# TensorE waits for its finished units at eight places of the feed-forward parts

## The edit

`unit` gets an argument `rest`: with it, TensorE first waits until all units before this one are finished. It is set in the first group of a section: at the fourth unit of a first input section that makes a norm (parts 1, 2 and 4), and at the first unit of an input section that makes none (the first section of part 3, whose norm is there already, and the second sections of all four parts). That is eight places; none is inside a loop.

```diff
-            def unit(u, s, kt, mh, ml, before_block=None, ring=2, behind=None, release=None):
+            def unit(u, s, kt, mh, ml, before_block=None, ring=2, behind=None, release=None, rest=False):
 
+                if rest:
+
+                    pe.wait_ge(unit_done, u)
                 pe.wait_ge(lo_ready, u + 1)
...
+                        rest = waits is not None and (s == 3 if norm else s == 0 and ring == DEEP and kt == KD)
                         if waits is not None and norm and s == 2 + late and ring > 2:
 
                             pe.wait_ge(rstd_ready, n_norm[0])
                         if waits is not None and before_unit is not None:
                             before_unit(s)
                         unit(u0 + 4 * i + s, s, kt, mh, ml, waits if s == 0 else spread if waits is not None and norm and s == 1 + late else None,
-                             ring, 2 if first_two else None)
+                             ring, 2 if first_two else None, rest=rest)
```

## What the kernel has to compute

```python
def rmsnorm(x, g):
    xf = x.astype(jnp.float32)
    y = xf * lax.rsqrt(jnp.mean(xf * xf, axis=-1, keepdims=True) + EPS) * g.astype(jnp.float32)
    return y.astype(x.dtype)

def swiglu_ffn(h, g, w_in, w_out):
    gate, up = jnp.split(rmsnorm(h, g) @ w_in, 2, axis=-1)
    return (jax.nn.silu(gate) * up) @ w_out
...
    for layer in range(DEPTH):
        h = h + 0.5 * swiglu_ffn(h, p['ffn1_g'][layer], p['ffn1_w_in'][layer], p['ffn1_w_out'][layer])
        ...
        h = h + y
        h = h + 0.5 * swiglu_ffn(h, p['ffn2_g'][layer], p['ffn2_w_in'][layer], p['ffn2_w_out'][layer])
```

## Baseline

| what | value |
|---|---|
| time, median of 3 runs (lowest to highest) | 2560.82 us (2560.78 to 2562.03) |
| profiled execution: its time, its span | 2561.19 us, 2559.5 us |
| TensorE matmul busy (PE) | 2528.0 us (99%) |
| VectorE busy, ScalarE busy | 1054.6 us (41%), 697.3 us (27%) |
| chain of work that ended last, share of TensorE | 96% (L1536: 88%) |
| granted TensorE clock, mean | 0.998 |
| matmuls in 20 us, first section, parts 1 to 4 | 152, 156, 152, 153 |
| matmuls in 20 us, second section, parts 1 to 4 | 156, 152, 156, 156 |

### One profiled run, no edit

How to read it: one execution, slowest core, us unless ns; L and a number is a source line. 1 busy time by engine, 2 the same in 40 slices (tenths; PEclk the granted TensorE clock), 3 DMA queues, 4 the chain that set the end, 5 groups by cost and what they waited for, 6 DMA issues and landing times.

```text
span 2559.5 us, 44070 instructions
## 1 busy us (share of the span) xinstructions
PE 2528.0 (99%) x18791; PEld 2458.5 (96%) x18791; DVE 1054.6 (41%) x1556; ACT 697.3 (27%) x994; POOL 338.6 (13%) x266
## 2 busy tenths in 40 slices
PE   8999999999999999999999999999999999999998
PEld 8999999989898989999999999999998789999998
DVE  4332334554545555332334343323335754332333
ACT  4221222121312232221222232212223542221221
POOL 0100113210111103100113211100121021100112
PEclk9999999999999999999999999999999999999999
DMA  5232232222223122232232442322324322232231
GB/s 151 82 103 62 83 95 83 83 79 67 87 67 94 55 71 85 88 106 59 82 95 72 140 113 82 98 75 75 91 82 117 114 76 79 82 107 58 83 96 48
DMA packets 394197, 221.71 MB, mean 87 GB/s; under 512 B 8592, under 2 KB 386544, under 8 KB 394064
## 3 DMA queue, kind: packets, MB, share of 16 engines
q1 hardware_dynamic: 389328, 205.22, 27.8%
q0 software_dynamic: 4544, 14.50, 1.7%
q10 hardware_dynamic: 192, 0.04, 0.0%
HBM read 206.01 MB, written 13.71 MB: 86 GB/s over the span
## 4 chain that ended last, share of the span: by engine, by line
PE 96%; DVE 2%; ACT 1%; DMA 0%; issue 0%; SPq 0%; POOL 0%; ACTq 0%; DVEq 0%; POOLq 0%
PE ps L1536 88%; PE ps L1914 1%; PE ps L1719 1%; PE ps L1705 1%; PE ps L1707 1%; PE ps L1706 1%; PE ps L1942 1%; PE ps L1966 1%; DVE wl L602 0%; PE ps L1819 0%; PE ps L1698 0%; DVE xl L917 0%; PE ps L1739 0%; ACT wh L597 0%; DMA xtok<-in_x_sample 0%; PE ps L1778 0%
## 5 line engine op out<-in xcount | busy, mean ns | idle before, releaser
L602 DVE TENSOR_TENSOR wl<-raw,wh 128x1024 fp32r<-128x1024 f32 (+3 forms) x352 | 446.6, 1269 | 1269.3 <-ACT wh L597 1268.9
L1536 PE MATMUL ps<-xh,wl 128*128 128x288 f32 x4000 | 861.0, 297 | 5.9 <-DVE xl L917 4.1
L1536 PE MATMUL ps<-xl,wh 128*128 128x288 f32 x4000 | 852.7, 295 | 0.0
L1536 PE MATMUL ps<-xh,wh 128*128 128x288 f32 x4000 | 852.6, 295 | 0.0
L597 ACT CAST wh<-raw 128x1024 fp32r<-128x1024 f32 (+3 forms) x352 | 375.8, 1068 | 1154.8 <-PE ps L1536 1153.6
L1536 PEld LDWEIGHTS ps<-xh,wl 128*128 128x128 f32 x4000 | 642.1, 189 | 11.9 <-DVE xl L917 4.8
L1536 PEld LDWEIGHTS ps<-xh,wh 128*128 128x128 f32 x4000 | 642.7, 189 | 0.0
L1536 PEld LDWEIGHTS ps<-xl,wh 128*128 128x128 f32 x4000 | 642.7, 189 | 0.0
L1536 PE MATMUL ps<-actl,wh 128*128 128x288 f32 x1408 | 301.1, 295 | 0.0
L1536 PE MATMUL ps<-acth,wl 128*128 128x288 f32 x1408 | 300.9, 295 | 0.0
L1536 PE MATMUL ps<-acth,wh 128*128 128x288 f32 x1408 | 299.0, 294 | 0.0
(11 more groups left out here) (247 smaller groups left out, 1641.6 us busy)
## 6 DMA issues: line engine op xcount, KB each, us to landing
raw<-in_ffn_w_in SPq DMA_DIRECT2D x176, 512.0 KB, 3.8
raw<-in_ffn_w_out SPq DMA_DIRECT2D x32, 768.0 KB, 4.8
raw<-in_ret_w_in SPq DMA_DIRECT2D x48, 512.0 KB, 3.9
raw<-in_ffn_w_out SPq DMA_DIRECT2D x32, 640.0 KB, 4.4
raw<-in_ret_w_out SPq DMA_DIRECT2D x32, 256.0 KB, 2.8
raw<-in_fox_w_kvf SPq DMA_DIRECT2D x16, 512.0 KB, 4.1
raw<-in_fox_w_q SPq DMA_DIRECT2D x8, 512.0 KB, 4.9
bias<-cum_scratch SPq DMA_DIRECT2D x16, 256.0 KB, 3.5
```

The costliest lines, as they stand in the source:

```text
L602: nc.vector.tensor_tensor(wl[:, s % SPLIT, 0:kt, :], raw[:, s, 0:kt, :], wh[:, s % SPLIT, 0:kt, :].bitcast(F32), ALU.subtract).then_inc(lo ...
L1536: mm = nc.tensor.matmul(out[:, a:z], w, x[:, a:z], start=start and n == 0, stop=stop and n == len(terms) - 1)
```

## Forecast, written ahead of the run

TensorE was taken to bound the input sections, leaving only matmul pace to change. 13 us regained, less 2 us for breaks and 1 us for units staying slow, gave 10 us gained: 2551 us, range 2542 to 2568.

## Measured

The kernel now needs 0.56% more time.

The changed kernel takes 2577.17 us (median of 5 runs, 2574.34 to 2578.0), the kernel before 2562.03 us beside it (5 runs, 2560.78 to 2564.82). The ratio is 1.0056 with a 95% interval of 1.0041 to 1.0071: slower by 0.56%, 15.1 us.

A forecast was written before the change was run, and what follows sets the result against it.

The forecast's parts named there:

- What bounds the kernel: Feed-forward input sections: TensorE always busy, no other engine ends a wait, so only the pace of matmuls can change.
- The two levels and their price: Input sections: 131.6 or 128.2 ns a matmul, 3.4 ns apart; a slow second section of 960 matmuls would regain 3.3 us.
- a restart from an empty queue settles on the fast level: Input sections behind the eight breaks: taken as likeliest, turning three slow first sections and one slow second section fast.
- the 13 us of gain: Four slow input sections turned fast: 3.4 to 3.9 us for each of three first sections, 3.3 us for one second.
- The forecast's own way to slower: Input sections: units after a break settle slow, costing 14 us plus 2 us of breaks: 2576 us; slower given 0.24.
- its 14 us for the four sections: The four fast input sections turn slow and lose 3.3 to 3.6 us each, 14 us in the way to slower.
- The price of a stop: At the eight added breaks: estimated at 0.25 us each, 2 us in all.

## Looking back

### Why the prediction was wrong

**The main cause.** In its input sections TensorE goes through its matmuls at one of two paces that hold to the section's end: 130.0 ns a matmul (the fast pattern) or 133.3 ns (the slow one). In the kernel before one of the two input sections of each part was fast; with the stops all eight were slow. The second sections of parts 1, 3 and 4 went from 124.8 to 128.09 us, and in part 2, whose first section was the fast one, both together went from 157.43 + 127.98 to 160.91 + 128.09 us. Without the stops' own share that is 3.2 us in each of the four parts, 12.7 us of the 16.1 us between the two profiled runs (the medians differ by 15.1 us). It is shown in both directions: with the stops ahead of the second sections taken away and the other four kept, all four second sections ran at 124.80 us and the kernel took 2563.59 us (ratio 0.9999, 0.9989 to 1.0009); with a stop put into them at the third unit instead they ran fast up to it and slow behind it, and the kernel took 2576.22 us.

**What bounds the kernel: right.** It was said that no other engine ends a wait in these sections and that only the pace of the matmuls can change. TensorE stayed at 99% and its busy time rose by 15.2 us, almost the whole of the 16.1 us.

**The two levels and their price: right.** 3.4 ns a matmul and about 3.3 us a section were read from the counts in 20 us, as 131.6 and 128.2 ns. The starts of the matmuls give 133.3 and 130.0 ns: the counts take in matmuls that reach over an end of the window, so both levels came out too low, but their difference of 3.3 ns hardly changes, and a second section without the stop's share differs by 3.2 us.

**The failed step: that a restart from an empty queue settles on the fast level.** It was taken as likeliest, and all of the 13 us of gain hung on it. Every restart settled on the slow one, and all input sections of the changed kernel ran slow. The trace before spoke for that: after the breaks that it has at 986 and 992 us, where other matmuls come between, the pairs went on at steps of 0.26 and 0.27 us for a whole unit, which is the slow pattern:

```profile
995.10 0.42 PE L1536 MATMUL ps<-xl,wh 128*128 128x288 f32 x2
995.37 0.43 PE L1536 MATMUL ps<-xh,wh 128*128 128x288 f32 x2
995.64 0.42 PE L1536 MATMUL ps<-xh,wl 128*128 128x288 f32 x2
```

The forecast's own way to slower, in which restarted units go slowly, named 2576 us, and 2577.17 us was measured. It had the mechanism right; that the figures agree so closely is in part luck, since its 14 us for the four sections measured 12.7 us and 1.5 us came up in a place that it did not name. It was given a chance of 0.24, against rows that bore it out and none that bore out the forecast.

**What no step of it saw: where the fast pattern comes from.** It was read as a level on which a section settles. It is a pattern that the kernel enters at particular moments and then holds. In every second section that ran fast, it begins with the first matmuls behind the output section (in part 1 of the kernel before with a short step of 0.25 us between pairs, from 248.79 us), and in all of these the first section of the part was slow. In the kernel before a second section was slow only in part 2, whose first one was fast. Each of the two disturbances that were tried loses the fast pattern for the rest of the section: a stop of 0.33 us, or merely one term done in three matmuls in place of two, without a pause (with that alone at the eight places the kernel took 2575.32 us, and with it alone at the third unit of the second sections 2572.29 us). So an empty queue is not needed for the loss; that the stop, too, acts by shifting the matmuls against each other fits this, but is not shown by itself. The first section of part 2 ran slow in every kernel but the one before, with a stop in it or without (160.4 to 161.0 us), and wherever the second section was then entered undisturbed, that one was fast. With the eight waits kept but set on a count that was already reached, the kernel took 2563.49 us (ratio 1.0004), so neither the instructions nor their place cost anything.

**The price of a stop: undersized.** It was put at 0.25 us, read from the one step of 0.49 us behind a break. It measures 0.33 us, since two steps are long, the one over the stop (0.48 us) and the next (0.38 us). The stop in part 3's first section cost nothing that the trace shows, as transposes already stood between the units there; the other seven at about 0.33 us make 2.3 us where 2 us were forecast.

**The rest** is 1.5 us at the end of the retention mixer in the profiled run, where the granted clock fell once more than in the profiled run before (below). With the 12.7 and the 2.3 us that makes 16.5 us; the changed kernel's profiled run was 0.4 us ahead (36.05 against 36.43 us) before it came to the first stop.

The Trainium skill, "TensorE: Matmul & The Clock Gate", section "Back-to-back issue gap", says that in a stream of weight loads and matmuls the spacing is set by both together. The trace agrees as far as it goes: the load of the next weights mostly starts 2 to 4 ns behind a matmul's start and runs about 188 ns beside it. For a single gap the same section of the Trainium skill has columns over 2.4 GHz plus about 2.5 ns, which makes an estimate of 122.5 ns for 288 columns; the measurement here is 130.0 or 133.3 ns for the same instructions, and it decides.

What stays open is why there are two patterns, why the slow one has a step of about 140 ns at every fourth matmul, and what decides which section of a part is the fast one. That both sections of a part can be made to run fast was not tried; by 3.3 ns a matmul an estimated 3.2 to 3.8 us would be gained in each part. No part of any kernel here had both: the one fast first section was followed by a slow second.

### What to carry to other kernels

Where one loop shows two paces in the same trace at the same clock, a matmul stream may have more than one self-holding pattern: count matmuls in equal windows of every section, and look at the exact step at which the faster one begins. Before a wait or a split is put into such a stream, ask what pattern it breaks, since one pause of 0.33 us cost about ten times that (3.2 us) in the section behind it. Test a wait by setting it on a count already reached: that tells the pause from the instruction.

### What was not expected of the hardware

- A matmul of 288 columns with its own weight load goes at 130.0 or at 133.3 ns for more than 100 us on end, at a granted clock of 1.00. Three disturbances, a stop, a stop with another cut of a term behind it, and the cut alone, all left the slow pattern behind them.
- What enters the fast pattern in a first section is delicate. In part 2 of the kernel before it began at 1000.4 us, right behind a weight load that started 30 ns after a matmul's start where others start 2 to 4 ns after it; with the waits that stop nothing, a load started 30 ns after at the same place and the section stayed slow (160.59 us).
- In the profiled run of the changed kernel the granted clock is below 1.00 in two windows at the end of the retention mixer, where before it was 1.00. Stretch, length, TensorE's matmuls of line 1536, clock, DMA share, GB/s:

```profile
920.00:940.00 20.00, 9.07 (x58) 0.95 0.22 78
940.00:960.00 20.00, 17.33 (x124) 0.97 0.23 65
```

  So it fell from 2.4 to 1.2 GHz there for a short while, amid matmuls of several kinds (those of this line kept TensorE busy for 9.07 of the first 20 us, all kinds together for 18.92), and this part took 84.13 in place of 82.61 us. The profiles of all four kernels in which TensorE really stops have it (84.11 to 84.13 us), those of the four without have not (82.60 or 82.61 us). Whether the stops bring it about, through the moment at which this part begins, was not tested. The kernel before loses some clock in some runs too: over nineteen of them, timed beside the first experiments, its mean granted clock lay between 0.995 and 0.998 and its span between 2558.4 and 2564.8 us.
